# Softmax of two attention mixers: pieces between maximum and exponential, and the probabilities multiplied on ACT

### What does this kernel compute?

```
h = rmsnorm(x, norm_gain)                       # x: 1024 x 2048, f32
q_a,k_a,v_a,z_a, q_b,k_b,v_b,z_b, g_a,g_b = split(h @ w_in)
att_a = attention(q_a, k_a, v_a)   # 16 heads of 64; chunk of 64 and 8 before it; clipped relative bias
att_b = attention(q_b, k_b, v_b)   # 16 heads, 2 of k/v; chunk and 1 before it; T5 bias, a sink per head
u_a = (silu(z_a) * att_a) @ w_branch_a ;  u_b = (silu(z_b) * att_b) @ w_branch_b
out = rmsnorm(x + (sigmoid(g_a)*u_a + sigmoid(g_b)*u_b) @ w_out, final_gain)
```

### What does the change do?

ACT, in place of DVE, multiplies `probs` by the reciprocal: the stages `a_norm` and `b_norm` go, and new stages `a_exp` and `b_exp` hold the exponential and the multiplication on ACT and the reciprocal on DVE. In own and bb segments such a stage, and ACT's `head_hi` as `gated_hi`, comes one tick behind the scores or values, so that each engine splits a piece in between; in kv segments it stays in the tick. Nearly all stages of attention move to other places; the pairs B0 to B2 move to own 3 to own 5, from kv 4 and later. ACT issues the loads of the biases, behind the exponential, and SP no longer does. `ext_sb` lies in memory that the first value tile takes later, so ACT waits for its store before that. Two banks of the A branch change places, and `u_out` 2 and 3 and `mix_turn` 1 to 3 move behind the start of the output product. Each "..." stands for lines left out.

```diff
...
-                at[seg][pos].append((s[0][0] + "_norm", *s[1:]))
+                later = pos if seg[0] == "kv" else pos + 1
+                at[seg].setdefault(later, []).append((s[0][0] + "_exp", *s[1:]))
+            if s[0] == "values":
+                at[seg].setdefault(pos if seg[0] == "kv" else pos + 1, []).append(("gated_hi", *s[1:]))
...
-        if m == 3:
-            put(("kv", 4, 0), 0, *scores(B, 0))
-        put(("kv", m + 1, 0), 1, ("k_split", m))
-        if m == 3:
-            put(("kv", 4, 0), 2, ("b_turn", 0))
+        put(("kv", m + 1, 0), 0, ("k_split", m))
+        if GROUPS[m + 1][0] == "z":
+            put(("kv", m + 1, 0), 2, ("own_turn", m + 1))
+        if m > 1:
+            put(("kv", m + 1, 0), 3, ("values", B, m - 2))
+            put(("kv", m + 1, 1), 0, ("gated_lo", B, m - 2))
...
-        if m == 3:
-            put(("kv", 4, 1), 0, ("values", B, 0), ("gated_lo", B, 0))
...
-        put(("kv", m + 1, 1), 2, ("own_turn", m + 1))
-        put(("own", m + 2), 0, ("a_turn", m, 1))
-        put(("own", m + 2), 2, ("values", A, m))
-        put(("own", m + 2), 4, ("gated_lo", A, m))
-    put(("own", 5), 1, ("kv_out", 4))
-    put(("kv", 5, 0), 0, ("own_out", 5), *scores(B, 1))
-    put(("kv", 5, 0), 1, ("k_split", 4))
-    put(("kv", 5, 0), 2, ("b_turn", 1), *scores(B, 2))
-    put(("kv", 5, 0), 3, ("own_turn", 5))
-    put(("own", 6), 0, ("values", B, 1))
-    put(("own", 6), 1, ("b_turn", 2))
-    put(("own", 6), 3, ("gated_lo", B, 1), ("values", B, 2))
-    put(("own", 6), 5, ("gated_lo", B, 2))
-    put(("kv", 5, 1), 0, ("own_out", 6), *scores(B, 3))
-    put(("kv", 5, 1), 2, ("b_turn", 3))
-    put(("kv", 5, 1), 3, *scores(A, 4, 0), ("own_turn", 6))
-    put(("own", 7), 0, ("values", B, 3), ("kv_out", 5))
-    put(("own", 7), 1, ("a_turn", 4, 0), *scores(A, 4, 1))
-    put(("own", 7), 2, ("gated_lo", B, 3))
-    put(("own", 7), 4, ("v_turn", 4))
-    put(("own", 7), 6, ("a_turn", 4, 1))
-    put(("kv", 6, 0), 0, ("own_out", 7), ("values", A, 4), *scores(B, 4))
-    put(("kv", 6, 0), 2, ("own_turn", 7))
-    put(("kv", 6, 0), 3, ("gated_lo", A, 4), ("b_turn", 4))
-    put(("own", 8), 1, ("values", B, 4))
+        if GROUPS[m + 1][0] == "q":
+            put(("kv", m + 1, 1), 2, ("own_turn", m + 1))
+        put(("own", m + 2), 1, ("a_turn", m, 1))
+        put(("own", m + 2), 3, ("values", A, m))
+        put(("own", m + 2), 5, ("gated_lo", A, m))
+        if m > 0:
+            put(("own", m + 2), 4, *scores(B, m - 1))
+            put(("own", m + 2), 7, ("b_turn", m - 1))
+    put(("own", 5), 0, ("kv_out", 4))
+    put(("kv", 5, 0), 0, ("own_out", 5), ("k_split", 4))
+    put(("kv", 5, 0), 2, ("own_turn", 5))
+    put(("kv", 5, 0), 3, ("values", B, 2))
+    put(("own", 6), 0, ("gated_lo", B, 2))
+    put(("kv", 5, 0), 3, *scores(B, 3))
+    put(("own", 6), 2, ("b_turn", 3))
+    put(("own", 6), 4, ("values", B, 3))
+    put(("own", 6), 5, ("gated_lo", B, 3))
+    put(("kv", 5, 1), 0, ("own_out", 6), *scores(A, 4, 0))
+    put(("kv", 5, 1), 1, ("own_turn", 6))
+    put(("kv", 5, 1), 3, ("a_turn", 4, 0))
+    put(("own", 7), 0, ("kv_out", 5), *scores(A, 4, 1))
+    put(("own", 7), 3, ("v_turn", 4))
+    put(("own", 7), 5, ("a_turn", 4, 1))
+    put(("kv", 6, 0), 0, ("own_out", 7), ("values", A, 4))
+    put(("kv", 6, 0), 1, ("gated_lo", A, 4), ("own_turn", 7), *scores(B, 4))
+    put(("kv", 6, 0), 3, ("b_turn", 4))
+    put(("own", 8), 1, ("values", B, 4), *scores(B, 5))
...
-    put(("own", 8), 5, *scores(B, 5))
-    put(("kv", 6, 1), 0, ("own_out", 8), ("b_turn", 5), *scores(B, 6))
-    put(("kv", 6, 1), 1, ("values", B, 5), ("gated_lo", B, 5))
-    put(("kv", 6, 1), 3, ("b_turn", 6), *scores(B, 7))
+    put(("own", 8), 5, ("b_turn", 5))
+    put(("kv", 6, 1), 0, ("own_out", 8), ("values", B, 5))
+    put(("kv", 6, 1), 1, ("gated_lo", B, 5), *scores(B, 6))
+    put(("kv", 6, 1), 3, ("b_turn", 6))
...
-    put(("own", 9), 1, ("values", B, 6))
-    put(("own", 9), 2, ("gated_lo", B, 6))
-    put(("own", 9), 3, ("b_turn", 7))
-    put(("own", 9), 5, ("values", B, 7))
-    put(("own", 9), 6, ("gated_lo", B, 7))
-    put(("kv", 7, 0), 0, ("own_out", 9))
-    put(("kv", 7, 0), 1, ("k_split", 5))
+    put(("own", 9), 2, ("values", B, 6), *scores(B, 7))
+    put(("own", 9), 3, ("gated_lo", B, 6))
+    put(("own", 9), 6, ("b_turn", 7))
+    put(("kv", 7, 0), 0, ("own_out", 9), ("values", B, 7))
+    put(("kv", 7, 0), 1, ("gated_lo", B, 7), ("k_split", 5))
...
-    put(("own", 10), 1, ("a_turn", 5, 0), *scores(A, 5, 1))
-    put(("kv", 7, 1), 0, ("own_out", 10), ("a_turn", 5, 1))
+    put(("own", 10), 2, ("a_turn", 5, 0))
+    put(("kv", 7, 1), 0, ("own_out", 10), *scores(A, 5, 1))
+    put(("kv", 7, 1), 3, ("a_turn", 5, 1))
...
-    put(("bb", 0), 2, ("v_turn", 5))
+    put(("bb", 0), 3, ("v_turn", 5))
...
-    put(("own", 11), 2, ("values", A, 5))
+    put(("own", 11), 3, ("values", A, 5))
...
-    put(("kv", 9, 1), 0, ("bb_out", 2), ("a_turn", 6, 0), *scores(A, 6, 1))
+    put(("bb", 2), 3, ("a_turn", 6, 0))
+    put(("kv", 9, 1), 0, ("bb_out", 2), *scores(A, 6, 1))
...
-    put(("own", 13), 2, ("v_turn", 6))
-    put(("own", 13), 4, ("values", A, 6))
-    put(("own", 13), 6, ("gated_lo", A, 6))
+    put(("own", 13), 3, ("v_turn", 6))
+    put(("own", 13), 6, ("values", A, 6))
+    put(("own", 13), 7, ("gated_lo", A, 6))
...
-    put(("own", 15), 1, ("a_turn", 7, 0), *scores(A, 7, 1))
+    put(("own", 15), 2, ("a_turn", 7, 0), *scores(A, 7, 1))
...
-    branch = {0: [("kv_out", 11)], 2: [("v_turn", 7)], 5: [("values", A, 7)], 6: [("gated_lo", A, 7)]}
+    branch = {0: [("kv_out", 11)], 2: [("v_turn", 7)], 5: [("values", A, 7)], 6: [("gated_hi", A, 7), ("gated_lo", A, 7)]}
...
-    for r, done in enumerate(A_DONE):
-        branch.setdefault(done, []).append(("u_out", r))
-        turn = done + (3 if r < 2 else 2)
-        (branch if turn < BRANCH_TICKS else out).setdefault(turn % BRANCH_TICKS, []).append(("mix_turn", r))
+    for r, done in enumerate(A_DONE[:2]):
+        branch[done] = branch.get(done, []) + [("u_out", r)]
+    branch[BRANCH_TICKS - 4] = branch.get(BRANCH_TICKS - 4, []) + [("mix_turn", 0)]
+    for t, s in ((0, ("mix_turn", 1)), (3, ("u_out", 2)), (6, ("mix_turn", 2)), (8, ("u_out", 3)), (11, ("mix_turn", 3))):
+        out.setdefault(t, []).append(s)
...
+        ext_sb = sb("ext_sb", [EXT_ROW[A] + HEADS, EXT], where=here)
...
-        ext_sb = sb("ext_sb", [EXT_ROW[A] + HEADS, EXT])
...
-        U_BANKS = (G_BANK, S_BANK, KV_BANK, S_BANK + 1)
+        U_BANKS = (G_BANK, S_BANK, S_BANK + 1, KV_BANK)
...
+        def load_bias(eng, near, mixer, m, loaded):
+            for a in range(2):
+                row = ext_rows[mixer, 2 * m + a]
+                shifted = bass.AP(row.tensor, row.offset, [[1, P], [1, NEAR]])
+                eng.dma_start(near[:, a], shifted).then_inc(loaded, 16)
+        def load_bias_a(eng, m):
+            load_bias(eng, bias_a[:, :, FAR:], A, m, bias_a_loaded)
+        def load_bias_b(eng, m):
+            load_bias(eng, bias_b, B, m, bias_b_loaded)
...
-            def load_bias(near, mixer, m, loaded):
-                for a in range(2):
-                    row = ext_rows[mixer, 2 * m + a]
-                    windows = bass.AP(row.tensor, row.offset, [[1, P], [1, NEAR]])
-                    sp.dma_start(near[:, a], windows).then_inc(loaded, 16)
-            def load_bias_a(m):
-                load_bias(bias_a[:, :, FAR:], A, m, bias_a_loaded)
-            def load_bias_b(m):
-                load_bias(bias_b, B, m, bias_b_loaded)
-            def tick(g, stages):
+            def tick(g):
...
-                for s in stages:
-                    if s[0] == "a_turn" and s[2] == 1 and s[1] < PAIRS - 1:
-                        sp.wait_ge(max_ready, a_use(s[1], 1) + 1)
-                        load_bias_a(s[1] + 1)
-                    if s[0] == "b_turn" and s[1] < PAIRS - 1:
-                        sp.wait_ge(max_ready, b_use(s[1]) + 1)
-                        load_bias_b(s[1] + 1)
...
-                tick(g, [])
+                tick(g)
...
-                    load_bias_a(0)
-                    load_bias_b(0)
+                    load_bias_a(sp, 0)
+                    load_bias_b(sp, 0)
...
-                    tick(SEGMENT_AT[seg] + j, piece_stages(seg, j))
+                    tick(SEGMENT_AT[seg] + j)
...
-                tick(AT_BRANCH + t, BRANCH_STAGES.get(t, []))
+                tick(AT_BRANCH + t)
...
-                tick(AT_OUT + t, [])
+                tick(AT_OUT + t)
...
-                    elif r == 2:
+                    elif r == 3:
...
+                        for mixer in range(2):
+                            act.wait_ge(ext_stored[mixer], 16)
...
-                elif name == "a_scores":
-                    use = a_use(s[1], s[2])
-                    act.wait_ge(max_ready, use + 1)
+                elif name == "a_exp":
+                    _, m, a = s
```

(31 more changed lines are left out.)

### Where does the old version spend its time?

One profiled execution on the slowest core, in us unless ns is written; L12 is line 12 of the kernel. 1 busy time (PEld: TensorE's weight loads), 2 busy tenths in 40 slices (PEclk: granted clock), 3 DMA queues, 4 the chain that ended last, 5 costly groups with the idle time before them and its releaser, 6 DMA issues.

```text
span 633.1 us, 8136 instructions; the slowest of 8 cores (627.7 to 633.1 us)
## 1 busy us (share of the span) xinstructions
PE 586.4 (93%) x3096; PEld 504.5 (80%) x3096; DVE 435.6 (69%) x553; ACT 370.0 (58%) x471; POOL 66.4 (10%) x54
## 2 busy tenths in 40 slices
PE   3999999999998989897899799999999999997994
PEld 2887889888898888776697587989888987886883
DVE  4997466757675767564856477674867557689995
ACT  5872325665556545654657376653746457666784
POOL 2762000001030100021020200100000000000012
PEclk9999999999999999798899699999999999999998
DMA  8985436739393856574578174786765668999992
GB/s 241 323 272 192 146 106 161 228 105 222 128 218 132 213 153 169 165 167 166 170 189 265 42 254 148 263 307 240 246 226 181 243 211 272 267 339 345 320 345 78
DMA packets 42391, 133.91 MB, mean 212 GB/s; under 512 B 5168, under 2 KB 9712, under 8 KB 42224
## 3 DMA queue, kind: packets, MB, share of 16 engines
q1 hardware_dynamic: 42352, 133.39, 67.8%
HBM read 132.27 MB, written 1.10 MB: 211 GB/s over the span
## 4 chain that ended last, share of the span: by engine, by line
PE 66%; DVE 13%; DMA 9%; ACT 7%; issue 4%; SPq 0%; POOL 0%; ACTq 0%; DVEq 0%
PE ps L754 20%; PE ps L698 13%; PE ps L699 13%; PE ps L700 13%; DVE w_lo L586 8%; DMA raw<-weights_in 7%; ACT w_hi L582 4%; PE ps L791 3%; PE ps L851 1%; DMA x_land<-x_t_in 1%; DMA bias_b<-ext_rows 1%; DVE k_cross L1239 1%; DVE probs L1262 1%; PE ps L858 1%; DVE kv_row L1234 1%
## 5 line engine op out<-in xcount | busy, mean ns | idle before, releaser
L586 DVE TENSOR_TENSOR w_lo<-raw,w_hi 128x1024 fp32r<-128x1024 f32 x205 | 256.7, 1275 | 92.7 <-ACT w_hi L582 89.3
L582 ACT ACTIVATE w_hi<-raw 128x1024 fp32r<-128x1024 f32 x205 | 211.5, 1055 | 116.8 <-PE ps L700 45.3
L698 PE MATMUL ps<-w_hi,x_hi 128*128 128x512 f32 x336 | 137.2, 408 | 16.3 <-DVE w_lo L586 16.3
L699 PE MATMUL ps<-w_lo,x_hi 128*128 128x512 f32 x336 | 134.1, 399 | 0.0
L700 PE MATMUL ps<-w_hi,x_lo 128*128 128x512 f32 x336 | 133.7, 398 | 0.0
L698 PEld LDWEIGHTS ps<-w_hi,x_hi 128*128 128x128 f32 x336 | 65.1, 194 | 32.9 <-issue 11.4
L754 PE MATMUL ps<-x_hi,w_hi 128*128 128x320 f32 x384 | 89.2, 314 | 0.0
L754 PE MATMUL ps<-x_hi,w_lo 128*128 128x320 f32 x384 | 88.6, 312 | 0.0
L754 PE MATMUL ps<-x_lo,w_hi 128*128 128x320 f32 x384 | 88.3, 311 | 0.0
L700 PEld LDWEIGHTS ps<-w_hi,x_lo 128*128 128x128 f32 x336 | 64.8, 193 | 14.5
L699 PEld LDWEIGHTS ps<-w_lo,x_hi 128*128 128x128 f32 x336 | 65.2, 194 | 12.1 <-issue 0.2
(11 more groups left out here) (145 smaller groups left out, 736.0 us busy)
## 6 DMA issues: line engine op xcount, KB each, us to landing
raw<-weights_in SPq DMA_DIRECT2D x205, 512.0 KB, 5.7
raw_late<-weights_in SPq DMA_DIRECT2D x23, 512.0 KB, 9.8
x_land<-x_t_in SPq DMA_DIRECT2D x16, 320.0 KB, 10.2
bias_a<-ext_rows SPq DMA_DIRECT2D x16, 128.0 KB, 6.4
bias_b<-ext_rows SPq DMA_DIRECT2D x16, 128.0 KB, 5.3
residual<-x_own_in SPq DMA_DIRECT2D x1, 1024.0 KB, 8.2
out<-y SPq DMA_DIRECT2D x4, 256.0 KB, 3.0
z_t<-final_gain_in SPq DMA_DIRECT2D x2, 256.0 KB, 6.9
```

Source lines behind the costliest of these rows:

```text
L582: nc.scalar.activation(w_hi[:, g % SPLIT], raw_piece(g), ACT.Copy).then_inc(hi_ready, 1)
L586: nc.vector.tensor_tensor(w_lo[:, g % SPLIT], raw_piece(g), w_hi[:, g % SPLIT].bitcast(F32), ALU.subtract).then_inc(lo_ready, 1)
L698: nc.tensor.matmul(out_ap, s_hi, m_hi, start=first, stop=False, skip_group_check=shared)
L699: nc.tensor.matmul(out_ap, s_hi, m_lo, start=False, stop=False, skip_group_check=shared)
```

### How fast was the old version?

| | us |
|---|---|
| median of three runs | 634.38 |
| the profiled execution | 634.87 |
| its span on the slowest core (core 3) | 633.1 |
| PE busy | 586.4 (93%) |
| DVE busy | 435.6 (69%) |
| ACT busy | 370.0 (58%) |
| POOL busy | 66.4 (10%) |

### Faster or slower?

The edit saved 2.6% of the run time.

The changed kernel took 618.82 us in the median (617.53 to 619.21), the kernel before beside it 634.78 us (632.96 to 636.62): a ratio of 0.9743 with an interval of 0.9711 to 0.9774, 2.6% faster, against a forecast of 623. Executions in which the cores of a die ran at a lower granted clock than the rest are left out of all times, unless the text names that clock. The profiled execution took 617.53 us, with a span of 615.7 us on core 6, the slowest.

A forecast was written before the change was run, and what follows sets the result against it. TensorE bounds the kernel; its idle time (27.5 us) and lower clock (10.4) leave 37.9 us at most. Terms 1.0 + 4.5 + 7.9 - 2.5 + 0.6 = 11.5 off 634.87 give 623.4, median 623; range 611 to 632.

The forecast's parts named there:

- lean rival: DMA issue hidden behind the exponential, bias in time, no clock dip: 615 us, 612 with output end in full; chance 0.24.
- Up to own 5: Attention from the first group to own 5: PE idle 5.2 us instead of 6.2, 1.0 us gained.
- Kv 5 to own 10: Attention from kv 5 to own 10: PE idle 11.3 us instead of 15.8, 4.5 us gained.
- B5 in own 8: Pair B5 in own 8: PE stalls 2.5 us, with the split behind the multiply late.
- 0.4 us per issue on ACT: Bias loads issued by ACT behind the exponential: 0.4 us each on the path, bounds 0 to 0.9.
- Clock: Stretches at half clock behind PE stalls: one and a half dips left, 2.5 us instead of 10.4, 7.9 gained.
- Own 12 to 15: Own 12 to own 15: 2.5 us lost, as ACT's and DVE's splits come later at A6 and A7.
- the term that I had put at 0: Kv 7, A5 heads: one more sigmoid/exp switch, two more table loads of 1.283 us, cost 0; 1.3 without cover.
- Output end: Branch and output product: 0.6 us booked of 3.6, since PE would wait for weights there; bounds 0 to 3.6.
- the rival that the transfers give the whole gain back: Program end: PE arrives earlier but waits for weights, gain given back, 633 to 634 us; no net change, chance 0.06.
- The slower rival: Eleven exponentials before own or bb splits: ACT's wait for the reciprocal holds each split; 644 us, chance 0.12.
- the two things that I held against this rival: In attention: a split stands ahead of each exponential in own groups; the first four places have 1.5 us of slack.

The follow-up runs named there:

- the control: The changed kernel run again with no edit, on the chip of some variants: 617.98, 618.84 and 618.86 us, ratio 0.9716 to the kernel before.

### Why the prediction came out as it did

The forecast was 4 us too high, inside the range, and several terms missed, mostly on one side. Of the lean rival's conditions two held (the issue hides, the loads come in time) and one nearly (one stretch at 0.50 left); the time lies between that rival and the forecast. The 5.5 us of stall that this rival saves are added up nowhere in the prediction. The range was 21 us wide and took in both, so that the time fell into it says little for the single terms. One label was wrong too: the pair of the earlier trace rows, which the prediction and some expectations call B7, is B6. Its scores stand in the second half of kv 6 and its transposes at its end, where PE waited 4.7 us. The numbers stand, the place in the layout is that of B6, and there 0.7 us was predicted and 1.04 measured.

- *Up to own 5*: 5.2 us of idle time predicted, 2.85 measured; gain 3.3 instead of 1.0. `tok` in kv 1 was there (1.65 us for 1.3), the values products in own 3 and own 5 cost 0.65 and 0.47 us (0.9 each), and kv 3, own 4 and the three B ends, 2.1 together, cost nothing. I had laid chains end to end, where DVE and ACT partly work side by side.
- *Kv 5 to own 10*: 11.3 predicted, 6.9 measured. B3 in own 6 cost 1.25 + 0.76 + 0.18 = 2.2 (2.6 predicted), B7 0.99 (2.0), own 10 0.62 (1.3), and B5 in own 8 nothing (2.5): this term failed. The 0.4 us per issue on ACT was wrong too: it is 0, as own 6 shows. Not foreseen was 1.83 us at the first A4 transposes, where `own_turn` 6's low half stands ahead; the one place at half clock left on this core begins right behind it.
- *Clock*: 1.7 us left instead of 2.5; gain 8.7, predicted 7.9. I had counted one and a half places for stalls of 1.6 to 1.9 us in own 8 and 9; the one that came lies at A4, behind its stall of 1.83 us. The length of a stall alone doesn't decide it: one of 2.16 us before (at 225.50) and one of 2.17 in the layout with DVE multiplying had no such place behind them.
- *Own 12 to 15*: 2.8 us lost, predicted 2.5. bb 2 came as worked out (1.26 for 1.2, and 0.20 without ACT's multiplication); own 15 cost 0.44 + 1.49 = 1.9 instead of 2.9. New are 0.49 us for `k_cross` ahead of the first A7 scores and the term that I had put at 0: at A5 the sigmoid of group 10, between two table loads, holds the exponential, and PE waited 0.73 us on core 6 and 0.5 to 2.1 on the cores of the control:

```profile
377.93 1.06 ACT L589 ACTIVATE w_hi<-raw 128x1024 fp32r<-128x1024 f32 x1 [0.93 <-DMA raw<-weights_in]
379.01 1.28 ACT L1039 ACT_TABLE_LOAD   x1
380.30 0.69 ACT L1039 ACTIVATE sig<-ps,small 128x512 f32<-128x512 f32 x1
381.01 1.28 ACT L1069 ACT_TABLE_LOAD   x1
...
382.31 0.83 ACT L1069 ACTIVATE probs<-probs,small 128x640 f32<-128x640 f32 x1
```

  The 3.3 us of table loads and sigmoid are the same on every core looked at; what differs is ACT's wait for the weights of the piece ahead of them: 0.21 us where PE waited 0.51 (core 5 of the control), 1.08 where it waited 2.06 (core 2).
- *Output end*: 0.6 booked, 0.8 measured on the slowest core, 1.75 by undoing it. My reason, that what PE reaches earlier there it will wait for, held for `mix_lo`, whose 3.1 us are gone while the output product is no shorter, and not for the branch. Whether the weight transfers are what takes it back is open: ACT did wait for them in 15 places of the output product, earlier and for longer as predicted (7.5 us in all, 3 places with 1.3 before), but PE felt only 1.5 us of it, and two `mix_turn`s and two `u_out`s moved into the output product as well. The layout with DVE multiplying reached its last segment 11.3 us earlier than the changed kernel and kept 10.3: the rival that the transfers give the whole gain back falls.
- *The sum*: 3.3 + 8.9 + 8.7 - 2.8 + 0.8 = 18.9, less 0.5 that the head took longer and 1.0 of busy time that I can't place, is 17.4: the difference of the spans (633.1 - 615.7). Predicted 11.5.
- *The slower rival* named the right mechanism and the wrong balance. In the old order the multiplication on ACT costs 16 us, in the layout 10.8. Of the two things that I held against this rival, the split ahead of each exponential is shown to count (13 us without it); the slack in kv pieces was not tested alone. What I didn't work out is the multiplication's price by itself: I spread it over the stall terms, so that a change that brings 28 us and gives back 11 looked like one of 12.

By the runs, step by step: 635.2 before, 618.9 with deferral, bias loads on ACT, later `gated_hi` and the new end, 608.0 with the new places, 618.8 with the multiplication on ACT; the first two are from one chip, the others each from another. How the 16 us of the first step divide isn't settled: taken from the changed kernel, the bias loads are worth 11 and the deferral 13, together more than 16, so they overlap or depend on the new places.

### What carries over to other kernels?

On engines that run their work in one order, a moved step costs the wait that it puts ahead of the next piece of the critical chain, and not only its duration: 0.28 us of extra duration became 1.07 us of delay at an A head, and the move cost 10.8 us in all. Price each part of a compound change by itself, since a part that loses can hide behind parts that win; undoing it alone shows this. Try a prefetch where its buffer comes free: seven microseconds hung here on issuing it behind its last reader and not at the next stage, though the prefetched data itself came in time at both places.

### What I had not expected of the hardware

ACT's DMA issues ran beside its own exponential (0.81 us of issue for two, 264.68 to 265.49, beside activations from 264.67 on, and no gap ahead of the multiplication but the reciprocal's). When ACT issued the same loads of 128 KB at the transposes (at B6 3.0 us behind the start of the exponential, 341.92 to 344.96), the biases still came in time, but ACT's waits for the weight pieces grew from 27.7 to 42.1 us on the slowest core; why is open.
